# The last residual addition as four adding transfers from GpSimd's queue

### What is the reference?

```python
    mix = jnp.concatenate([ret_out, diff_out], axis=-1) @ w_out
    x = x + rmsnorm(mix, norm_mix_post)          # first residual

    u = rmsnorm(x, norm_ffn_pre) @ w_up
    f = jnp.square(jax.nn.relu(u)) @ w_down
    x = x + rmsnorm(f, norm_ffn_post)            # last residual
```

### Which lines change?

VectorE no longer adds in the last residual (`i` is 2 there). SyncE stores `x1`, as the first residual has left it, to the output in one transfer behind the loads of the first down-projection block. GpSimd waits for that store and then, for each two scaled blocks of `y`, issues a transfer that adds them to the output in HBM. The last wait is for these four.

```diff
+        self.s_first = sem("f_residual_stored")
@@ sync
-        for k in range(KT):
-            sp.wait_ge(self.s_res, KT + k + 1)
-            sp.dma_start(g["y_d"].rearrange("p (k n) -> p k n", k=KT)[:, k, :], x1[:, k, :]).then_inc(self.s_y, 16)
-        sp.wait_ge(self.s_y, 16 * KT)
+            if b == W_DOWN:
+                sp.wait_ge(self.s_res, KT)
+                sp.dma_start(g["y_d"], x1[:].rearrange("p k n -> p (k n)")).then_inc(self.s_first, 16)
+        sp.wait_ge(self.s_y, 16 * KT // 2)
@@ gpsimd
         sum_squares(2)
         power(2)
+        pool.wait_ge(self.s_first, 16)
+        for k in range(0, KT, 2):
+            pool.wait_ge(self.s_scaled, KT + k + 2)
+            c = slice(k * COLS, (k + 2) * COLS)
+            nc.gpsimd.dma_start(self.g["y_d"][:, c], self.y[:, k:k + 2, :].rearrange("p k n -> p (k n)"), accum_op=ALU.add).then_inc(self.s_y, 16)
@@ vector, residual(i)
             def add(k):
+                if i:
+                    return
                 dve.wait_ge(self.s_scaled, done + k + 1)
                 nc.vector.tensor_tensor(out=self.x1[:, k, :], in0=self.x1[:, k, :], in1=self.y[:, k, :], op=ALU.add).then_inc(self.s_res, 1)
```

### What does the profiler show before the change?

How to read it: one execution, slowest core, us unless ns; L and a number is a source line. 1 busy time by engine, 2 the same in 40 slices (tenths; PEclk the granted TensorE clock), 3 DMA queues, 4 the chain that set the end, 5 groups by cost and what they waited for, 6 DMA issues and landing times.

```text
span 795.0 us, 15741 instructions; the slowest of 8 cores (790.1 to 795.0 us)
## 1 busy us (share of the span) xinstructions
PE 761.4 (96%) x5131; PEld 655.8 (82%) x5131; DVE 397.1 (50%) x683; ACT 336.8 (42%) x706; POOL 183.4 (23%) x202
## 2 busy tenths in 40 slices
PE   4999899999999799999999999999999999999995
PEld 2888677777787578887888878789989999999995
DVE  3745351212234774544454445556567877854422
ACT  3653433333334535433343353355675464553420
POOL 0211231121221132222233313322433323200000
PEclk9999999999999899999999999999999999999998
DMA  8979998878557714022112211236463456456501
GB/s 237 306 207 266 294 285 246 216 241 216 137 135 205 231 38 139 31 59 86 59 59 72 97 51 59 55 133 213 166 208 120 137 183 206 143 184 212 177 37 54
DMA packets 55771, 123.23 MB, mean 155 GB/s; under 512 B 7696, under 2 KB 28560, under 8 KB 53520
## 3 DMA queue, kind: packets, MB, share of 16 engines
q1 hardware_dynamic: 55696, 122.24, 51.2%
HBM read 109.80 MB, written 11.16 MB: 152 GB/s over the span
## 4 chain that ended last, share of the span: by engine, by line
PE 81%; DMA 6%; DVE 5%; issue 3%; ACT 2%; POOL 1%; SPq 1%; DVEq 0%; POOLq 0%; ACTq 0%
PE bank L1841 44%; PE bank L657 12%; PE bank L578 9%; PE bank L1941 4%; PE bank L1919 3%; DMA w_raw<-wblk 3%; DVE w_lo L328 2%; PE bank L1930 2%; DMA x<-xt 1%; DMA k_scratch<-kT_out 1%; PE bank L1890 1%; PE bank L1987 1%; PE bank L1879 1%; PE bank L1965 1%; ACT w_hi L314 1%
## 5 line engine op out<-in xcount | busy, mean ns | idle before, releaser
L1841 PE MATMUL bank<-w_hi,rows_hi 128*128 128x512 f32 x512 | 207.7, 406 | 0.0
L1841 PE MATMUL bank<-w_hi,rows_lo 128*128 128x512 f32 x512 | 201.7, 394 | 0.0
L1841 PE MATMUL bank<-w_lo,rows_hi 128*128 128x512 f32 x512 | 201.6, 394 | 0.0
L1841 PEld LDWEIGHTS bank<-w_hi,rows_hi 128*128 128x128 f32 x512 | 97.5, 190 | 28.1 <-issue 9.2
L1841 PEld LDWEIGHTS bank<-w_hi,rows_lo 128*128 128x128 f32 x512 | 97.2, 190 | 21.3
L1841 PEld LDWEIGHTS bank<-w_lo,rows_hi 128*128 128x128 f32 x512 | 97.4, 190 | 18.7
L328 DVE SCALAR_TENSOR_TENSOR w_lo<-w_raw,gains,w_hi 128x512 fp32r<-128x512 f32 x120 | 88.8, 803 | 40.8 <-ACT w_hi L314 37.8
L1506 DVE TENSOR_TENSOR rows_lo<-x,rows_hi 128x1024 fp32r<-128x1024 f32 (+1 forms) x34 | 42.1, 1237 | 128.5 <-ACT rows_hi L1277 128.4
L1187 POOL TENSOR_TENSOR rotated<-cos_term,sin_term 128x512 f32<-128x512 f32 x32 | 43.0, 1345 | 236.5 <-DVE sin_term L1527 236.5
L578 PE MATMUL bank<-cols_hi,w_hi 128*128 128x260 f32 x316 | 90.9, 288 | 1.8 <-DVE w_lo L328 1.2
L578 PE MATMUL bank<-cols_lo,w_hi 128*128 128x260 f32 x316 | 89.4, 283 | 0.0
(11 more groups left out here) (233 smaller groups left out, 1221.9 us busy)
## 6 DMA issues: line engine op xcount, KB each, us to landing
w_raw<-wblk SPq DMA_DIRECT2D x100, 512.0 KB, 7.2
x<-xt SPq DMA_DIRECT2D x30, 512.0 KB, 4.9
x_rows<-xr SPq DMA_DIRECT2D x16, 512.0 KB, 10.2
cache_kT<-kct SPq DMA_DIRECT2D x8, 1024.0 KB, 9.5
cache_v<-vct SPq DMA_DIRECT2D x8, 1024.0 KB, 9.7
k_scratch<-kT_out SPq DMA_DIRECT2D x16, 256.0 KB, 5.8
v_scratch<-v SPq DMA_DIRECT2D x16, 256.0 KB, 6.5
k_raw<-k_scratch SPq DMA_DIRECT2D x16, 256.0 KB, 3.9
```

The lines of the kernel that those rows point to most:

```text
L1841: last = nc.tensor.matmul(out, x, w, start=(k == 0 and q == 0), stop=(k == KT - 1 and q == 2))
```

### What were the times without the change?

| what | us |
|---|---|
| time, median of 2 runs | 798.17 |
| profiled execution's own time | 796.97 |
| its span, slowest core (core 3) | 795.0 |
| spans of the eight cores | 790.1 to 795.0 |
| PE busy | 761.4 (96%) |
| DVE busy | 397.1 (50%) |
| ACT busy | 336.8 (42%) |
| POOL busy | 183.4 (23%) |
| granted TensorE clock, slowest core | 0.988 |

### Faster or slower?

New time over old: 1.0081, so slower.

| | kernel before | changed kernel |
|---|---|---|
| time, median | 798.03 us (10 runs) | 805.17 us (11 runs) |
| ratio, 95% interval | | 1.0081 [1.0066, 1.0096] |
| profiled execution, its span | 796.97 us, 795.0 us | 802.46 us, 800.8 us |
| spans of the eight cores | 790.1 to 795.0 us | 794.8 to 800.8 us |
| tail on eight cores, median (range) | 10.2 us (10.0 to 10.8) | 16.8 us (15.6 to 17.9) |

The changed kernel is 0.81% slower, 6.5 us. (One of the changed kernel's eleven runs took 868.57 us with half of its cores at a lower granted clock; the ratio leaves it out, the median does not, which is why the medians lie 7.1 us apart.) "Tail" is worked out for each core from its own trace: from the start of GpSimd's root of the norm (`col_rstd`) to the end of the core's span. Its median grew by 6.6 us, so the whole difference lies there.

A forecast was written before the change was run, and what follows sets the result against it. TensorE bounds the kernel almost to its end, then VectorE's chain. Issues ending at 791.1 us plus landing give 793.2 to 796.9 us against 795.0; weighed with 799.4 without overlap, about 1 us over 798.2: 799 us, range 795 to 805.

The forecast's parts named there:

- Within 2%: Verdict on the whole kernel's time: a change of at most 2% either way, given a chance of 0.96.
- The change acts only behind the last matmul, and the early store costs nothing.: Tail behind the down projection; TensorE waits for no weights there, so the early 1040 KB store was given no time.
- VectorE is done 2.7 us earlier.: VectorE's tail: without eight additions, eight scalings end at about 789.9 us, 2.7 us before the last addition ended.
- Four issues at 0.86 us each: GpSimd's adding transfers in the tail: four issues of 0.86 us from 787.6 us end at 791.1 us.
- The landing takes 2.1 to 5.8 us: Landing of the adding transfers: between 2.1 us alone and 5.8 us in traffic, ending between 793.2 and 796.9 us.
- If the transfers cannot overlap, 4.4 us later: Rival for the tail: each transfer costs at least 0.86 + 2.1 us, end 799.4 us; a third of the weight.

### Why was the prediction right in its verdict and small in its size?

The changed kernel took 805.17 us, 0.81% more (6.5 us), where 799 us, about 1 us more, was predicted with a range of 795 to 805 us. "Within 2%" held. The time came to the upper end of the range: the median lies just above it, and the kernel before times the ratio, 798.17 x 1.0081 = 804.6 us, just inside. The loss was several times the one forecast. The cause of the loss: an addition that VectorE did in 2.9 us of its chain went into transfers that move 1.07 MB at 190 instead of 350 GB/s, and whose last one was issued 6.1 us late for want of room for its descriptors, the entries that tell a DMA engine what to move.

- *The change acts only behind the last matmul, and the early store costs nothing.* Right. The down projection took 91.95 us before and after; with the early store alone added to the kernel before, the ratio was 0.9992 [0.9971, 1.0012].
- *VectorE is done 2.7 us earlier.* Right as a duration (5.68 us before, 2.77 us after, 2.9 us less), but not all of it was there to be had. With the additions taken away and eight stores still issued by SyncE, the tail fell by 2.0 us and the time by 1.7 us, because the queue issues stores 0.47 us apart and the scalings come at 0.35 us.
- *Four issues at 0.86 us each, a figure taken from an arithmetic operation.* Near in size, by luck: GpSimd was busy 2.88 us with the first three, 0.96 us each. The start was late by a little: the first issue began 1.38 us after the first scaling did, where two scalings (0.75 us) had been allowed.
- *The landing takes 2.1 to 5.8 us, bounds taken from plain stores of 256 KB.* This term was mis-sized. Those rows price transfers that do not add. With room for all four, the adding transfers of 260 KB landed after 6.4 us at the median, and the same four without adding after 2.9 us: 4.5 us of tail, 3.1 us of time. The landing is no latency behind the last issue but a queue that moves at 190 GB/s: 1.07 MB at that rate take 5.6 us, against 3.1 us at 345 GB/s, and the four overlap on the DMA engines without getting faster. The start and the end are slower still (108 GB/s in the second microsecond of traffic, 133 GB/s in the last but one), so from the first packet to the last the adding took 7.5 us and the plain move 3.3 us. Packet size is not the reason: with the same 4160 bytes each, an adding packet took 333 ns at the median and a plain one 173 ns. The prediction named a possible reason (the output is read and written again) and then gave it only a share of a latency. It also added the landing to the end of the last issue, while the profile counts it from the start of the issue, so its bounds held one issue of 0.86 us too many; that hid a part of what it lacked. The Trainium skill, "Collectives: The Full Stack", "The bandwidth ceiling: the fold count and why AG ≠ RS ≠ AR", puts the halving of a ReduceScatter against an AllGather down to the two source reads of an add and not to the adding itself. The rates here, 190 to 350 GB/s, a factor of 1.8, are a like halving; that the reads cause it here no run shows.
- *If the transfers cannot overlap, 4.4 us later, with a third of the weight.* The outcome lay nearest to this rival, by a neighbouring mechanism. The first three did overlap; only the fourth waited, until all three had landed: in both runs of the changed kernel, on all eight cores, its issue started 0.25 or 0.26 us after the third had landed, when the DMA engines had run dry (17 GB/s in the last microsecond before its issue, 0 in the next). That cost 3.5 us of time and 3.1 us of tail. Two edits remove the gap, one by giving more room and one by needing less: 1344 instead of 1024 bytes per partition (ratio 1.0030 instead of 1.0074), and two transfers of 520 KB instead of four of 260 KB at 1024 bytes (1.0034).
- A gap of 6.1 us is thus worth 3.1 to 3.5 us: the DMA engines moved the first three transfers in most of it. What is lost shows in the landings: the fourth landed 4.3 to 4.6 us after the third in the changed kernel, and 1.3 to 1.7 us after it with more room.

The descriptor room was in the text of the kernel (`dynamic_dma_scratch_size=1024`), and the prediction left it out of account. The Trainium skill, "DMA: Bandwidth & Descriptors", "SWDGE vs HWDGE vs iDMA", says that GpSimd's queue writes its descriptors into rings set aside in SBUF, and "Terms" on the same page gives a descriptor 16 bytes; "The descriptor swizzle" counts 9 reads and 9 writes per DMA engine for a transfer of 1 MiB to 128 partitions. The trace of the adding transfers agrees with the 9: four made 576 packets, 576 / 4 / 16 = 9. The plain ones, in packets of twice the bytes, made 320 / 4 / 16 = 5. An estimate from these pages: 1024 / 16 = 64 entries, and with two reads to each of eight writes and one to finish, 17 entries a transfer, three fit (51) and four do not (68), while 1344 bytes (84 entries) hold all four. The runs bear out what fits at both sizes, but not the moment of release: by this count the 13 free entries and the 17 of the first transfer would have been enough at 791.75 us, when it had landed, and the fourth issue came at 796.26 us, after the third. How an adding transfer's entries are counted, and why all three had to land, no run shows.

Left open: whether the 190 GB/s are set by the DMA engines or by the memory that eight cores write at once. No kernel was run on one core. The packets' times speak for the engines but do not settle it: with 2080 bytes each, the median packet took 180 ns on every core of three runs, and 77 to 94% of the packets were within 3 ns of it. 2080 bytes in 180 ns on 16 engines are 185 GB/s. Left open, too, is whether plain transfers would have waited at 1024 bytes; they were run with 1344 alone.

### What carries over to other kernels?

Moving an addition from an engine into the transfer pays only if the transfer's own rate is not the end of the program: price it by its bytes at the rate of an adding transfer (190 GB/s here, against 350 plain), not by the latency of a plain store. Before a queue of GpSimd's is put on the path, count its transfers against the descriptor room the program sets aside; few wide transfers need less of it than many narrow ones of the same bytes. And when an engine in a tail is relieved, look at the pace of what follows it (here 0.47 us per store) for how much of the relief can come through.

### What did the runs show of the hardware that was not expected?

- With 1024 bytes per partition set aside, three adding transfers over 128 partitions were issued at once and the fourth waited, on all eight cores (gaps of 4.6 to 6.8 us). It waited for all three and not for the first: its issue started 0.25 or 0.26 us after the last of them had landed, on 16 of 16 cores in two runs. The room does not go by bytes: two transfers of 520 KB (288 packets) fitted, four of 260 KB (576 packets) did not.
- Such a wait has no semaphore: the chain of waits calls it "issue" (7.51 us), and the issue's own length (0.89 us) is no greater for it. It is read from the start time in GpSimd's timeline.
- An adding transfer kept GpSimd busy for 0.94 to 0.96 us when several followed one another, a plain one of the same bytes for 0.62 us (2.46 us for four), and SyncE's queue 0.47 us for a store of half the size.
- With more room, four adding transfers moved 187 to 198 GB/s while the DMA engines were shown as fully busy; in the changed kernel it was 135 to 191 GB/s, and with two larger transfers 191 to 212 GB/s. Plain ones moved 345 to 350 GB/s. For the same 1.07 MB four adding transfers made 576 packets and four plain ones 320. A packet of 4160 bytes took 333 ns when adding and 173 ns when not, at the median.
